# The first join and the low-rank rows put ahead of the first substitution steps in VectorE's order for the decayed-rule prompt

## The chip, the cores and the metric

The program runs on one core of a Trainium2 chip. The metric is the device time of one execution in microseconds (us); lower is better. The kernel before takes 4436.97 us, the median of three executions (4436.82 to 4441.56). Everything that follows was read from one further execution, which the hardware profiler recorded.

## What is computed

The program is one inference step of a two-layer hybrid decoder for a prompt of 1024 tokens and 64 sample tokens. The change touches one of its stages: the RWKV-7 heads over the prompt in layer 0. Per head (8 heads of width 64) the reference is a scan over tokens:

```
decay = exp(-exp(w_log));  a = sigmoid(a0 + ad @ a2);  g = sigmoid(gd) @ g2
kk = l2norm(k * k_k);      k = k * (1 + (a - 1) * k_a)
step:  sa = S @ (-kk)
       S  = S * decay + sa x (kk * a) + v x k
       y  = S @ r
```

`w_log` and `a` come from low-rank products: two narrow column groups of the input row (after a tanh for the decay) times small matrices.

## The kernel before

`rwkv_prompt` replaces the scan by a chunked form: 8 chunks (NT = 8) of 128 tokens, each with a lower triangular system per head that has to be inverted. The inverse is built in two parts. `substitute` on VectorE (lines 2876 and 2878) does the 16 x 16 diagonal blocks, all blocks and heads at once on 64 partitions, row by row: fifteen pairs of one multiply and one reduce, each longer than the last. Then three doublings on TensorE join the blocks: `product(i, q)`, a copy to SBUF on ScalarE, `join(i, q)`, and `add_join(i, q)` on VectorE (line 2888), which adds the joined part from PSUM into the inverse, for q = 0, 1 and 2.

Chunks are software-pipelined in slots t = -2 to 9, and the order of every engine's work inside a slot is written out by hand. In slot t, chunk t + 2 is prepared (`add_rkv`, `sum_k`, `add_rank`, `decays`, `keys`, `tilde`), chunk t + 1 goes through `substitute`, chunk t is joined and masked, chunk t - 1 is solved against the state and gives its output and the next state, and chunk t - 2 is scaled and stored. The names in the code: `new` is "chunk t + 2 exists", `nxt` chunk t + 1, `now` chunk t.

All instructions of an engine issue in that order; an instruction that waits for a semaphore holds up everything behind it on its engine. For what follows these chains matter:

- `add_rank(t+2)` (line 2829, two instructions) adds a bias to two low-rank products that TensorE leaves in PSUM (`lowrank`, lines 2376 and 2378). TensorE's third low-rank product (line 2381) waits for the first of these additions, because it writes the same PSUM bank. Behind it on TensorE's queue stand, in this order, `solve(t-1)` (2508), `product(t, 1)` (2452), `cumulate(t+2)` (2387 and 2390), `outputs(t-1)` (2485 to 2518), `join(t, 1)` (2471, 2473) and the second grams (2412). `product(t, 1)` also waits for `add_join(t, 0)`.
- `cumulate(t+2)` waits for `decays(t+2)` on VectorE (line 2835), and the last instruction of `keys(t+2)` on VectorE (line 2850) waits for both matmul groups of `cumulate`.
- `sum_k(t+2)` (lines 2823, 2824) waits for a square on ScalarE. Its result goes to GpSimd (`root_k`, line 2740), which comes back in `keys`. On GpSimd `level(t+1, 1)` (line 2755) stands behind `root_k` and waits for `product(t, 1)` on TensorE.
- `substitute(t+1, 1, ...)` waits for a DMA (line 2317) that SyncE issues after the gram of chunk t + 1 has been written out block by block and read back (`gather_blocks`).
- `gate_low(t+3)` (line 2805) closes a slot and waits for ScalarE (`tanh_low`), which stands at the end of ScalarE's slot.

Of the kernel before, what the change touches and what calls it, by code (L numbers as in the profile page):

```python
# [116 lines left out]
def bc(ap, axis, n):  # L117

    shape = list(ap.shape)
    new = ap.unsqueeze(axis)  # L120
    shape.insert(axis, n)
    return new.to_broadcast(shape)
# [2091 lines left out]
def rwkv_prompt(nc, C, R, prw, mixed, shift_in, scr, W, spare, mixT, state_out, shift_out):  # L2214
# [12 lines left out]
    with Phase(nc, "rw") as ph:  # L2227
# [46 lines left out]
        def has(i):  # L2274
            return 0 <= i < NT
# [4 lines left out]
        def heads(ap):  # L2280
            return ap.rearrange("p (h d) -> p h d", h=H)
# [511 lines left out]
        def _(dve):  # L2793
# [14 lines left out]
            def add_rkv(i):  # L2808
                if i:
                    dve.wait_ge(s["rk_done"], i)  # L2810
                    dve.wait_ge(s["tilded"], 4 * i)
                if i >= 4:
                    dve.wait_ge(s["s_sum"], i - 3)
                    dve.wait_ge(s["bv_done"], i - 3)
                dve.tensor_tensor(cur[:], prv[:, :V0], raw[:, :V0], ALU.add)
                dve.tensor_tensor(vv[i % 4][:], prv[:, V0:V0 + RW_W], raw[:, V0:V0 + RW_W], ALU.add)\
                    .then_inc(s["shifted"], 1)
                dve.wait_ge(s["shifted"], i + 1)
                dve.tensor_tensor(kk[:], cur[:, RW_W:], par["k_k"][:], ALU.mult).then_inc(s["kk_made"], 1)

            def sum_k(i):
                dve.wait_ge(s["kk_squared"], i + 1)
                step(dve.tensor_reduce(s8[:, i], heads(sqk[:]), AX.X, ALU.add))
                dve.tensor_scalar(m8[:, i], s8[:, i], 1e-6, None, ALU.add).then_inc(s["mk_done"], 1)

            def add_rank(i):
                for n in range(2):
                    dve.wait_ge(s["lowrank"], 3 * i + n + 1)
                    dve.tensor_tensor(za[:, n, :], PS[:, 5 - n, :], par["wa0"][:, n, :], ALU.add).then_inc(s["za_done"], 1)

            def decays(i):
                dve.wait_ge(s["zt_done"], 2 * i + 1)
                if i:
                    dve.wait_ge(s["expd"], 4 * i)
                dve.tensor_scalar(gp[:], za[:, 0, :], 0.5 * RW_DECAY, 0.5 * RW_DECAY, ALU.mult, ALU.add)\
                    .then_inc(s["logw_done"], 1)
                dve.wait_ge(s["zt_done"], 2 * i + 2)
                step(dve.tensor_scalar(za[:, 1, :], za[:, 1, :], 0.5, 0.5, ALU.mult, ALU.add))

            def keys(i):  # L2840
                dve.scalar_tensor_tensor(kf[:], za[:, 1, :], 1.0, par["k_a"][:], ALU.subtract, ALU.mult)\
                    .then_inc(s["dve_step"], 1)
                step.n += 1
                dve.wait_ge(s["kk_rooted"], i + 1)
                step(dve.tensor_tensor(heads(kk[:]), heads(kk[:]), bc(r8[:, i], 2, DH), ALU.mult))
                dve.scalar_tensor_tensor(kf[:], kf[:], 1.0, cur[:, RW_W:], ALU.add, ALU.mult).then_inc(s["kf_done"], 1)
                step(dve.tensor_tensor(bb[:], kk[:], za[:, 1, :], ALU.mult))
                dve.wait_ge(s["summed"], i + 1)
                dve.wait_ge(s["ecm_sum"], i + 1)
                dve.tensor_tensor(gp[:], PS[:, 4, :], gp[:], ALU.subtract).then_inc(s["gp_done"], 1)  # L2850
# [17 lines left out]
            def substitute(i, first, last):  # L2868

                if first == 1:  # L2870
                    dve.wait_ge(s["setup"], 3)
                    dve.wait_ge(s["sub_in"], 16 * (i + 1))
                    if i:
                        dve.wait_ge(s["x_out"], 32 * i)
                for r in range(first, last):
                    step(dve.tensor_tensor(subP[:, :r, :r], bc(subN[:, :r, r], 1, r),
                                           subX[:, :r, :r].rearrange("p j c -> p c j"), ALU.mult))
                    step(dve.tensor_reduce(subX[:, r, :r], subP[:, :r, :r], AX.X, ALU.add))
                if last == BASE:
                    dve.tensor_copy(subXT[:], subX.rearrange("p r c -> p c r")).then_inc(s["sub_done"], 1)  # L2880

            def add_join(i, q):
                for g in range(2):
                    dve.wait_ge(s["x_sum"], 2 * TOP * i + 2 * q + g + 1)
                    if q < 2:
                        x = join_columns((XX[:, 0], XX[:, 1 + i % 2]), g, 4 + q)
                        o = PS[:, 2 + g, :].rearrange("p (a q w) -> p a q w", q=2, w=2 ** (4 + q))
                        ins = dve.tensor_tensor(x, o, x, ALU.add)
                    else:
                        ins = dve.tensor_copy(group(xt(i, g))[:HB, :, HB:], group(PS[:HB, 2 + g, :GROUP * HB]))  # L2890
                    ins.then_inc(s["x_added"], 1)
# [13 lines left out]
            def centre(i):  # L2905
                dve.wait_ge(s["y_sum"], i + 1)
                step(dve.tensor_reduce(ym[:, i], heads(PS[:, 6, :]), AX.X, ALU.add))
                step(dve.tensor_scalar(ym[:, i], ym[:, i], -1.0 / DH, None, ALU.mult))
                if i:
                    dve.wait_ge(s["y_turned"], i)  # L2910
                dve.tensor_tensor(heads(y[:]), heads(PS[:, 6, :]), bc(ym[:, i], 2, DH), ALU.add).then_inc(s["centred"], 1)

            def next_state(i):
                if i + 1 < NT:
                    dve.wait_ge(s["expd"], 4 * (i + 1) + 3)
                    step(dve.tensor_tensor(ecs[:, i], ecm[:, i, :, 1], ecm[:, i + 1, :, 0], ALU.mult))
                    scale = ecs[:, i]
                else:
                    scale = ecm[:, i, :, 1]
                dve.wait_ge(s["s_sum"], i + 1)  # L2920
                for q in range(2):
                    rows = slice(q * DH, (q + 1) * DH)
                    ins = dve.tensor_tensor(S0[rows, :, rows], pairs(PS[:, 7, :])[rows, :, rows], S0[rows, :, rows],
                                            ALU.add)
                step(ins)
                dve.tensor_tensor(S0[:], S0[:], bc(scale, 2, P), ALU.mult).then_inc(s["s0_done"], 1)
# [6 lines left out]
            def scale_y(i):  # L2933
                dve.wait_ge(s["y_rooted"], i + 1)
                step(dve.tensor_tensor(heads(y[:]), heads(y[:]), bc(yr[:, i], 2, DH), ALU.mult))
                dve.wait_ge(s["gw_done"], i + 1)
                step(dve.tensor_tensor(y[:], y[:], gw[:], ALU.mult))
                dve.wait_ge(s["bv_done"], i + 1)
                dve.tensor_tensor(y[:], y[:], bv[:], ALU.add).then_inc(s["y_done"], 1)
# [5 lines left out]
            for t in slots:  # L2945
                new, nxt, now, old, gone = has(t + 2), has(t + 1), has(t), has(t - 1), has(t - 2)
                if gone:
                    scale_y(t - 2)
                if new:
                    add_rkv(t + 2)  # L2950
                if nxt:
                    substitute(t + 1, 1, 7)
                if new:
                    sum_k(t + 2)
                if now:
                    add_join(t, 0)
                if new:
                    add_rank(t + 2)
                if nxt:
                    substitute(t + 1, 7, 10)  # L2960
                if new:
                    decays(t + 2)
                    keys(t + 2)
                if nxt:
                    substitute(t + 1, 10, BASE)
                if now:
                    add_join(t, 1)
                if old:
                    centre(t - 1)
                    next_state(t - 1)  # L2970
                if now:
                    mask2(t, 0)
                if has(t + 3):
                    add_low(t + 3)
                if new:
                    tilde(t + 2)
                if now:
                    add_join(t, 2)
                    mask2(t, 1)
                    mask2(t, 2)  # L2980
                if new:
                    sum_bonus(t + 2)
                if old:
                    variance(t - 1)
                if has(t + 3):
                    gate_low(t + 3)
# [1194 lines left out]
```

## Time and profile before

| what | us |
|---|---|
| median of three executions | 4436.97 (4436.82 to 4441.56) |
| the profiled execution | 4435.05 |
| its span on the core | 4433.3 |
| `rwkv_prompt` in it | about 430 to 880 of the span |
| slots t = 2, 3, 4 (from `gate_low` to `gate_low`) | 44.9, 47.8, 47.2 |

Over the whole span TensorE is busy 87%, VectorE 51%, GpSimd 28% and ScalarE 21%, but the program is a row of stages with a barrier between them, so these shares say little of one stage. TensorE's granted clock is 0.906 of full on average. Times in rows are counted from the start of the span. In a timeline the bracket at the end of a row is the time for which the engine stood idle before it and what released it. Matmul ends are modelled by the profiler; GpSimd's lengths are rough.

### The profile page before, as it was taken

The numbers are of one execution on the slowest core, as the hardware profiler recorded it, in microseconds if no ns is written. First come the engines' busy times: TensorE is split into PE (matmuls) and PEld (weight loads), VectorE is DVE, ScalarE is ACT, GpSimd is POOL, SyncE is SP. The second block draws the span as 40 slices with busy tenths as digits, with TensorE's granted clock in tenths as the row PEclk, the third lists the DMA queues.
The fourth block names the chain that finished last, engine by engine and source line by source line (L and its number), as shares of the span: only waits on it lengthen the run. The fifth ranks groups of instructions, "written<-read, shape, count | busy, mean of one in ns | idle before, by whom it ended". The sixth has DMA issues, their size and how long they took to land. (4 is left out here: it accounts for less than half of the span.)

```text
span 4433.3 us, 64635 instructions
## 1 busy us (share of the span) xinstructions
PE 3850.3 (87%) x23996; PEld 3574.0 (81%) x23996; DVE 2240.9 (51%) x4008; ACT 939.4 (21%) x1746; POOL 1227.3 (28%) x929
## 2 busy tenths in 40 slices
PE   8997688766989889999999699776796889999996
PEld 8997477645763389999999599775785879999996
DVE  3264688343230226655656566326774266565654
ACT  2000333134332211111111222103542031111112
POOL 4221233221000123323332133214542243333321
PEclk9998789866799999999999899887887989999997
DMA  5244211031026211111110122222223121111111
GB/s 175 86 148 164 75 41 27 15 103 41 2 67 221 77 37 53 49 36 52 33 57 19 28 96 89 72 83 60 62 52 91 43 66 33 57 33 52 37 38 49
DMA packets 365128, 290.62 MB, mean 66 GB/s; under 512 B 100471, under 2 KB 325815, under 8 KB 364577
## 3 DMA queue, kind: packets, MB, share of 16 engines
q1 hardware_dynamic: 316904, 231.15, 18.0%
q10 hardware_dynamic: 48060, 57.33, 3.8%
q8 instruction: 98, 1.61, 0.1%
q14 instruction: 66, 0.54, 0.0%
HBM read 216.39 MB, written 73.99 MB: 66 GB/s over the span
## 5 line engine op out<-in xcount | busy, mean ns | idle before, releaser
L983 PE MATMUL fup_acc<-ffn_high,fup_wh 128*128 128x364 f32 (+1 forms) x2112 | 699.2, 331 | 39.4 <-POOL fup_wl L907 33.8
L984 PE MATMUL fup_acc<-ffn_low,fup_wh 128*128 128x364 f32 (+1 forms) x2112 | 697.9, 330 | 0.0
L985 PE MATMUL fup_acc<-ffn_high,fup_wl 128*128 128x364 f32 (+1 forms) x2112 | 695.7, 329 | 0.0
L983 PEld LDWEIGHTS fup_acc<-ffn_high,fup_wh 128*128 128x128 f32 x2112 | 400.1, 189 | 42.0 <-POOL fup_wl L907 32.8
L1143 DVE TENSOR_TENSOR trunk_xT<-fup_dn,trunk_xT 128x364 f32<-128x364 f32 x528 | 282.7, 535 | 245.5 <-PE fup_dn L1001 245.5
L984 PEld LDWEIGHTS fup_acc<-ffn_low,fup_wh 128*128 128x128 f32 x2112 | 400.2, 189 | 0.0
L985 PEld LDWEIGHTS fup_acc<-ffn_high,fup_wl 128*128 128x128 f32 x2112 | 400.0, 189 | 0.0
L999 PE MATMUL fup_dn<-fup_gh,fup_dh 128*128 128x364 f32 (+1 forms) x1056 | 348.3, 330 | 21.3 <-issue 21.3
L1000 PE MATMUL fup_dn<-fup_gl,fup_dh 128*128 128x364 f32 (+1 forms) x1056 | 347.3, 329 | 0.0
L1001 PE MATMUL fup_dn<-fup_gh,fup_dl 128*128 128x364 f32 (+1 forms) x1056 | 346.7, 328 | 0.0
L335 PE MATMUL p_acc<-p_wh,even_in_high 128*128 128x296 f32 (+1 forms) x936 | 281.6, 301 | 10.0 <-DVE even_in_low L374 7.4
L336 PE MATMUL p_acc<-p_wl,even_in_high 128*128 128x296 f32 (+1 forms) x936 | 281.9, 301 | 0.0
L337 PE MATMUL p_acc<-p_wh,even_in_low 128*128 128x296 f32 (+1 forms) x936 | 280.7, 300 | 0.0
L1056 ACT ACTIVATE fup_conv<-fup_hp,fup_cur 128x1024 f32<-128x1024 f32 x88 | 109.6, 1246 | 574.3 <-DVE fup_hs L1118 574.3
L1131 DVE SCALAR_TENSOR_TENSOR fup_conv<-fup_hp,fup_cur,fup_conv 128x1024 f32<-128x1024 f32 x176 | 225.4, 1281 | 3.1
L999 PEld LDWEIGHTS fup_dn<-fup_gh,fup_dh 128*128 128x128 f32 x1056 | 199.3, 189 | 21.8 <-issue 21.8
L983 PE MATMUL gqkv_acc<-odd_in_high,gqkv_wh 128*128 128x364 f32 (+1 forms) x576 | 191.3, 332 | 27.5 <-DVE odd_in_low L1086 25.0
L907 POOL TENSOR_TENSOR fup_wl<-fup_ws,fup_wh 128x1024 fp32r<-128x1024 f32 x88 | 212.3, 2413 | 7.0
L924 POOL COPY fup_cur<-ffn_taps 128x4 f32 (+1 forms) x88 | 16.4, 186 | 707.2 <-DVE fup_conv L1132 707.2
L1115 DVE TENSOR_TENSOR fup_hp<-fup_acc,fup_rs 128x364 f32<-128x364 f32 (+1 forms) x264 | 125.6, 506 | 160.6 <-PE fup_acc L985 147.1
L1000 PEld LDWEIGHTS fup_dn<-fup_gl,fup_dh 128*128 128x128 f32 x1056 | 199.9, 189 | 0.0
L1001 PEld LDWEIGHTS fup_dn<-fup_gh,fup_dl 128*128 128x128 f32 x1056 | 199.1, 189 | 0.0
(715 smaller groups left out, 8457.9 us busy)
## 6 DMA issues: line engine op xcount, KB each, us to landing
fup_ws<-in_ffn_w_up SPq DMA_DIRECT2D x88, 512.0 KB, 3.9
fup_ds<-in_ffn_w_down SPq DMA_DIRECT2D x22, 1024.0 KB, 5.9
fs_kp<-in_cache_fox_k SPq DMA_DIRECT2D x64, 256.0 KB, 3.0
fs_vp<-in_cache_fox_v SPq DMA_DIRECT2D x64, 256.0 KB
ev<-p_o ACTq DMA_DIRECT2D x104, 148.0 KB, 1.8
p_ws<-in_ev_w_in SPq DMA_DIRECT2D x12, 1184.0 KB, 6.8
qkv<-gqkv_conv ACTq DMA_DIRECT2D x24, 544.0 KB, 2.7
gqkv_ws<-in_od_w_in SPq DMA_DIRECT2D x24, 512.0 KB, 4.0
```

The source lines that it names most:

```text
L335: pe.matmul(ps, xh[:, k, cols], wh[:, b, k], start=(k == 0), stop=False)
L336: pe.matmul(ps, xh[:, k, cols], wl[:, b, k], start=False, stop=False)
L337: mm = pe.matmul(ps, xl[:, k, cols], wh[:, b, k], start=False, stop=(k == KD - 1))
L907: pool.tensor_tensor(wl[:, b], ws[:, b], wh[:, b], ALU.subtract).then_inc(low, 1)
L983: pe.matmul(ps, wh[:, b, k], xh[:, k, c0:c0 + w_], start=(k == 0), stop=False)
L984: pe.matmul(ps, wh[:, b, k], xl[:, k, c0:c0 + w_], start=False, stop=False)
L985: mm = pe.matmul(ps, wl[:, b, k], xh[:, k, c0:c0 + w_], start=False, stop=(k == KD - 1))
L999: pe.matmul(ps, dh[:, s, cols], gh[:, s, c0:c0 + w_], start=(s == 0), stop=False)
L1000: pe.matmul(ps, dh[:, s, cols], gl[:, s, c0:c0 + w_], start=False, stop=False)
L1001: mm = pe.matmul(ps, dl[:, s, cols], gh[:, s, c0:c0 + w_], start=False, stop=(s == 1))
L1131: dve.scalar_tensor_tensor(cp, hp[:, b, j:j + SEQ], cur[:, b, j:j + 1], cp, ALU.mult, ALU.add)
L1143: dve.tensor_tensor(xT[:, t, c0:c0 + w_], dn[m % 2][:, :w_], xT[:, t, c0:c0 + w_], ALU.add).then_inc(added, 1)
```

## The change

In VectorE's order of a slot, `add_join(t, 0)` and `add_rank(t+2)` now stand ahead of `substitute(t+1, ...)`, and `sum_k(t+2)` stands behind `add_rank`. The substitution's rows 1 to 9, which were two pieces (1 to 6 and 7 to 9) with the other steps between them, are one piece. No instruction is added or removed, and no other engine's order changes.

```diff
                 if new:
                     add_rkv(t + 2)
-                if nxt:
-                    substitute(t + 1, 1, 7)
-                if new:
-                    sum_k(t + 2)
                 if now:
                     add_join(t, 0)
                 if new:
                     add_rank(t + 2)
+                    sum_k(t + 2)
                 if nxt:
-                    substitute(t + 1, 7, 10)
+                    substitute(t + 1, 1, 10)
                 if new:
                     decays(t + 2)
                     keys(t + 2)
```

## Rows read from the trace of the kernel before

**Rows 1.** Busy time of each engine by stretch; columns: stretch, length, engines, PEclk, DMA share, GB/s.

```profile
591.00:636.00 45.00, 37.35 (x331) 33.70 (x329) 40.11 (x74) 15.23 (x30) 17.21 (x13) 0.96 0.18 51
636.00:684.00 48.00, 40.40 (x330) 36.87 (x330) 38.19 (x74) 15.26 (x30) 16.13 (x14) 0.89 0.17 48
...
880.00:4433.30 3553.30, 3117.33 (x18504) 2883.08 (x18504) 1749.56 (x3151) 785.54 (x1472) 971.49 (x746) 0.91 0.20 59
```

**Rows 2.** Waits of VectorE, 430 to 880 us; total us, times, longest us.

```profile
DVE rw_low L2805 <- ACT rw_low L2577: 32.8, 8, 7.5
...
DVE rw_subP L2876 <- DMA rw_subN<-rw_blocks_d: 15.6, 5, 6.0
DVE rw_gp L2850 <- PE rw_PS L2390: 15.2, 4, 5.5
```

**Rows 3.** Timeline of VectorE, slot t = 3; start us, length us, engine, line.

```profile
642.22 0.15 DVE L2876 TENSOR_TENSOR rw_subP<-rw_subN,rw_subX 64x1 f32<-64x1 f32 x1 [0.35 <-DMA rw_subN<-rw_blocks_d]
...
644.65 0.69 DVE L2823 TENSOR_REDUCE rw_s<-rw_e 128x8 f32<-128x512 f32 x1
...
645.45 1.28 DVE L2888 TENSOR_TENSOR trunk_xT<-rw_PS,trunk_xT 128x512 f32<-128x512 f32 x2
646.65 1.28 DVE L2829 TENSOR_TENSOR rw_za<-rw_PS,rwt_wa 128x512 f32<-128x512 f32 x2
...
649.47 0.43 DVE L2835 TENSOR_SCALAR rw_gp<-rw_za 128x512 f32<-128x512 f32 x1
...
652.20 0.69 DVE L2847 TENSOR_TENSOR rw_za<-rw_kk,rw_za 128x512 f32<-128x512 f32 x1
657.48 0.69 DVE L2850 TENSOR_TENSOR rw_gp<-rw_PS,rw_gp 128x512 f32<-128x512 f32 x1 [4.59 <-PE rw_PS L2390]
...
666.60 1.27 DVE L2888 TENSOR_TENSOR trunk_xT<-rw_PS,trunk_xT 128x512 f32<-128x512 f32 x2
```

**Rows 4.** Timeline of TensorE, slot t = 3.

```profile
643.17 1.02 PE L2378 MATMUL rw_PS<-rwt_wa,rw_lowT 128*128 128x512 f32 x2
647.39 1.13 PE L2381 MATMUL rw_PS<-rwt_g,rw_lowT 128*128 128x512 f32 x2 [3.19 <-DVE rw_za L2829]
...
655.06 1.14 PE L2387 MATMUL rw_PS<-rw_gp,rw_cen 128*128 128x512 f32 x2
...
666.79 1.16 PE L2412 MATMUL rw_PS<-trunk_xT,rw_bkT 64*128 64x128 f32 x16
```

**Rows 5.** Timeline of TensorE, slots t = 1 and t = 2.

```profile
553.71 2.08 PE L2381 MATMUL rw_PS<-rwt_g,rw_lowT 128*128 128x512 f32 x2 [4.17 <-DVE rw_za L2829]
...
602.16 1.12 PE L2381 MATMUL rw_PS<-rwt_g,rw_lowT 128*128 128x512 f32 x2 [2.81 <-DVE rw_za L2829]
...
606.69 1.02 PE L2387 MATMUL rw_PS<-rw_gp,rw_cen 128*128 128x512 f32 x2
```

**Rows 6.** TensorE busy and granted clock (PEclk) by stretch, t = 2 and 3.

```profile
602.20:609.70 7.50, 7.50 (x56) 1.00 0.03 13
647.40:657.50 10.10, 10.10 (x50) 0.66 0.00 1
```

**Rows 7.** Timeline of VectorE, slots t = 0, 1 and 6.

```profile
507.07 0.15 DVE L2876 TENSOR_TENSOR rw_subP<-rw_subN,rw_subX 64x1 f32<-64x1 f32 x1 [4.12 <-DMA rw_subN<-rw_blocks_d]
...
548.55 0.15 DVE L2876 TENSOR_TENSOR rw_subP<-rw_subN,rw_subX 64x1 f32<-64x1 f32 x1 [2.99 <-DMA rw_subN<-rw_blocks_d]
...
782.20 0.15 DVE L2876 TENSOR_TENSOR rw_subP<-rw_subN,rw_subX 64x1 f32<-64x1 f32 x1 [6.04 <-DMA rw_subN<-rw_blocks_d]
...
798.67 0.69 DVE L2888 TENSOR_TENSOR trunk_xT<-rw_PS,trunk_xT 128x512 f32<-128x512 f32 x1 [1.09 <-PE rw_PS L2473]
```

**Rows 8.** Timeline of VectorE (DVE), then of GpSimd (POOL), t = -1 and 0.

```profile
476.75 1.12 DVE L2835 TENSOR_SCALAR rw_gp<-rw_za 128x512 f32<-128x512 f32 x1
...
518.00 1.75 DVE L2847 TENSOR_TENSOR rw_za<-rw_kk,rw_za 128x512 f32<-128x512 f32 x1
...
475.01 2.58 POOL L2755 TENSOR_TENSOR rw_NL<-trunk_xT,rw_upper 128x512 f32<-128x512 f32 x2
```

## The prediction

> **What bounds the kernel now.** I read the busy time by stretch first, to find the stage and to see what it is worth. The change acts only in `rwkv_prompt`, about 450 of 4433 us; the 3553 us behind it run the same code [rows 1]. Inside, a slot takes 44.9 to 47.8 us, and VectorE is busy for 40.1 of 45 us in slot t = 2 and for 38.2 of 48 in slot t = 3 [rows 1]. So the slots are bound by VectorE's order plus its waits, and the question is which waits the new order removes. VectorE's waits over the stage name three that matter [rows 2]: the one for ScalarE at the end of a slot (32.8 us in 8), the one for the DMA in front of the substitution (15.6 us in 5) and the one of line 2850 for `cumulate` (15.2 us in 4). The first stays: what it waits for is a chain that VectorE itself starts late in the slot, and nothing of that moves. The timelines then show what stands behind the other two.
>
> The DMA wait is 0.35 us in slot 3 [rows 3], 4.12, 2.99 and 6.04 in slots 0, 1 and 6 [rows 7], and what is left of the sum, 2.1, in slot -1. Slots 2, 4 and 5 have none.
>
> The wait for `cumulate` is 4.59 us in slot 3 [rows 3], and TensorE's timeline shows why. It finishes the second low-rank product at 644.2, stands idle for 3.19 us until VectorE's first `add_rank`, and needs 7.7 us from line 2381 (647.39) to line 2387 (655.06) [rows 4]. In slot 2 the same idle time is 2.81 us, and the same stretch takes 4.5 us (602.16 to 606.69) [rows 5]. The difference is the clock: granted 1.00, so 2.4 GHz, in slot 2, and 0.66 in slot 3, most of it at 1.2 GHz [rows 6]. Slot 2 has no wait at line 2850. So the 15.2 us are a cost of the clock, 3.2 us of matmul time after an idle stretch, in slots 1, 3 and 4 (5.5, 4.6, 4.3), and a short wait (0.8) in slot -1.
>
> **The pieces.** From rows 3, start to start: steps 1 to 6 take 2.43 us (642.22 to 644.65), `sum_k` 0.80, `add_join` 1.20, `add_rank` 1.20, steps 7 to 9 take 1.62 (647.85 to 649.47), `decays` with `keys` to the end of line 2847 3.42 (649.47 to 652.89), and from line 2850 to the next join 9.12 (657.48 to 666.60). Nothing is added or removed, so in a slot without waits the order changes nothing by itself. Moved are 3.2 us (join, rank, `sum_k`) to the front of 4.05 us (steps 1 to 9). No DMA and no other queue is moved past.
>
> **The new order in slot 3, at full clock.** VectorE is ready at 641.87 (642.22 less the wait). The join's matmuls are done by then or a few tenths later: TensorE starts the low-rank product behind them before 643.17 [rows 4]. Join to 643.1. The two low-rank products end at about 643.3 (estimate, one product of 0.9 us earlier) and 644.2, so `add_rank` waits for TensorE where it never did: its halves run 643.3 to 643.9 and 644.2 to 644.8, a new wait of 0.55 us in all. `sum_k` ends at 645.6, steps 1 to 9 at 649.7. TensorE starts line 2381 at 644.2, 3.2 us earlier, and is through `product(t, 1)` 4.5 us later, at 648.7.
>
> Now GpSimd. It starts `level` when the first half of that product is done, about 648, and runs two instructions. Slot -1 shows what happens beside it: with line 2755 on GpSimd from 475.01, line 2835 takes 1.12 us on VectorE instead of 0.43; in slot 0 line 2847 takes 1.75 instead of 0.69 [rows 3, 8]. That is 0.7 to 1.1 per GpSimd instruction, 1.4 to 2.1 for two. In slots 1, 3 and 4 VectorE idled through it before, so it cost nothing; when the wait goes, this comes back. In slots 0, 2 and 5 it was paid already. I take 1.4 (steps 7 to 9 are short, as in slot -1) and keep 2.1. The Trainium skill, SBUF — State Buffer, "Who interferes with whom", says that a VectorE instruction with two inputs in SBUF and a GpSimd one that reads SBUF exclude each other while a reduce never takes part. It speaks against this change, since it moves more two-input steps under GpSimd; the rows agree in kind, and by the rule the full length of both (2.6 us) could be lost per slot, 1.2 more than I take.
>
> So `decays` starts at 651.1, its result is out at 651.5, and line 2850 is reached at 654.5. TensorE, ready at 648.7, waits from there to 651.5. **The idle stretch on TensorE has not gone: it has moved from in front of line 2381 (3.19 us) to in front of line 2387 (2.8 us).** From there TensorE needs 11.7 us to its next grams (655.06 to 666.79 [rows 4]), so 663.3; VectorE reaches the join at 663.6 and its second half, which is what needs TensorE's last matmul, at 664.2. That leaves a margin of 0.9 us. Before it was 666.60: a gain of 3.0 in this slot, 2.6 of it clock and 0.4 cover.
>
> **The sum at full clock.** Slot -2: there is no substitution, `sum_k` only moves behind `add_rank` and in front of `decays`, and GpSimd's root for `keys` starts later: a loss of 0.8 (0 to 1.0). Slot -1: the wait of 2.1 is covered, but the low-rank product comes late there (TensorE at half clock); gain 1.0 (0 to 2.1). Slot 0: VectorE is ready at 502.95 (507.07 less the wait), the moved 3.2 us fit under the 4.12 of the DMA: gain 3.5 (3.2 to 3.8). Slot 1: TensorE idles from 549.5 [rows 5], so the low-rank products end there, `add_rank` ends at 550.2 and `sum_k` at 551.0, while the DMA landed at 548.55 [rows 7]: of 3.2 only 0.75 is cover, with 0.6 less contention 1.3; and 5.5 less 2.0 of clock, 3.5; together 4.8. Slot 2: 0.55 lost, 0.6 less contention (1.4 for 2.0), 0. Slot 3: 3.0. Slot 4: no cover; 4.3 less 2.0, 2.2 (4.3 being what is left of 15.2). Slot 5: 0, as slot 2. Slot 6: the join of 1.2 goes under the 6.04 us of the DMA, and TensorE, which gets `x_added` earlier, is less late for the next join (1.09 of wait [rows 7]): 2.0 (0 to 2.3). Slot 7 has neither substitution nor new chunk: 0. Sum: -0.8 + 1.0 + 3.5 + 4.8 + 0 + 3.0 + 2.2 + 0 + 2.0 = 15.7.
>
> **The clock again.** Idle stretches of 2.8 to 4.2 us in front of line 2381 halved the clock in three of five slots (1 to 5) [rows 5, 6]. The new one of 2.8 us is of the same size, and I expect the same: about three of five. The price of one is the same 3.2 us of matmul time, less the margin of 0.9: 2.3 to 2.4 us, now as a wait of the second join (line 2888) for `join(t, 1)`. Three times 2.4 is 7.2. 15.7 - 7.2 = 8.5. The Trainium skill, TensorE: Matmul & The Clock Gate, "What's actually happening", says that the half clock is the default and activity releases it; which idle stretches cost it depends by its account on their place against the chip's own timing, which fits 2.81 us without and 3.19 us with a drop.
>
> Against the profiled execution, 4435.05 (span 4433.3 and 1.75 around it), this gives 4426.5. The median of the runs is 1.9 higher, as it would be if ordinary runs lose one drop more than the profiled one; the changed kernel's median then lies between 4426.5 and 4428.4. **I forecast 4427**, with 4422 to 4432 as this case's own range (two to four drops, contention 1.4 or 2.1).
>
> **Rivals.**
> A, the clock stays up: TensorE's idle time is short enough, or split, and no slot after the change drops. 4435 - 15.7 = 4419. For it: 2.8 us left the clock at 1.00 in slot 2 [rows 5, 6]. Against it: 3.19 us did not. Chance 0.2.
> B, every slot drops: five times 2.4 is 12, the gain is 3.7 and the time 4431 to 4433: covers are won (7.4 us), and what the clock cost before is paid at the new place. For it: all five slots now have the same idle stretch. With it goes the case that the covers of slots -1 and 6 fail. Chance 0.25.
> C, slower: a drop at the new place lasts longer than the old one. Then the whole chain behind line 2387 is slow, with `outputs` and `join(t, 1)` in it. All of it at 7.7 / 4.5 would be 11.7 x 0.7 = 8.2 more, less 0.9, so up to 7.3 a slot; it decides from 15.7 / 5 = 3.1 a slot. At 4.1 in five slots, 20.5 - 15.7 = 5 us slower, 4440 (at most 4456). For it: outputs and join had full clock in most slots, since the drop ended before them. Chance 0.07.
> D, the change does nothing that can be seen, since the waits only change their names (line 2850 into line 2829 and line 2888): 4435 to 4437. Against it: the DMA waits of 4.12 and 6.04 have nothing of TensorE behind them. Chance 0.05.
> The forecast has the remaining 0.43.
>
> **How the numbers follow.** A measurement of this kernel tells about 0.2% from no change, 8.9 us, so faster means under 4428.1. A, and two thirds of the forecast's case, and little of B: 0.2 + 0.29 + 0.03 = 0.52. Slower 0.06. Same 0.42. The range from 4418 to 4436 takes in A, the forecast and B, and leaves out C and most of D.
>
> **What would show it.** In the changed trace: the DMA wait in front of line 2876 gone or under 0.5 us in every slot, and in slot 6 some 4 us of it at the join (line 2888) instead; a wait of a few tenths at line 2829 for lines 2376 and 2378; TensorE idle under 0.3 us in front of line 2381 and 2 to 3 us in front of line 2387; granted clock near 1.00 from line 2381 to 2387 in slots 1 to 5; where it falls behind that, a wait of 1 to 3 us at the second join and little at line 2850; the slots 44.5 to 45 us long without a drop and 47 with one. I am wrong if the second join waits in slots at full clock (the margin of 0.9 is not there), or if steps 1 to 9 take much over 5.5 us beside GpSimd.

## The result, and the profile after

The changed kernel takes 4454.28 us (median of 20 runs, 4437.5 to 4471.7) against 4441.32 us of the kernel before in its 20 runs (4427.98 to 4451.92): ratio 1.0034, 95% interval 1.0024 to 1.0043. It is slower by 13 us between the medians, 15 us by the ratio, where 10 us less was forecast, and lies outside the range. The profiled execution of the changed kernel took 4453.19 us, with a span of 4451.5; that is 18.2 us more span than before.

The slots show where. A slot is counted from one `gate_low` (line 2805) to the next; the last column runs from the end of slot 4 to the last state update (line 2923), near the end of the stage.

| us | slot -2 | slot -1 | slot 0 | slot 1 | slot 2 | slot 3 | slot 4 | rest |
|---|---|---|---|---|---|---|---|---|
| before | 24.1 | 35.0 | 42.6 | 49.4 | 44.9 | 47.8 | 47.2 | 136.4 |
| after | 24.1 | 34.1 | 40.5 | 49.1 | 51.1 | 51.1 | 51.1 | 143.0 |
| difference | 0.0 | -1.0 | -2.1 | -0.4 | +6.3 | +3.3 | +3.9 | +6.7 |

The sum is 16.7 us; 1.5 us of the span's 18.2 are lost ahead of the stage, in code that is the same. The slots without a chunk t - 1 (-2 to 0) behave about as the cover of the DMA waits promised. From slot 2 on the kernel settles into a period of 51.1 us, which four of these rows show (VectorE's timeline; start, length, engine, line; in brackets the idle time before the instruction and its releaser):

```profile
588.37 1.09 DVE L2805 TENSOR_SCALAR rw_low<-rw_low 128x128 f32<-128x128 f32 x1 [3.41 <-ACT rw_low L2577]
...
639.47 1.09 DVE L2805 TENSOR_SCALAR rw_low<-rw_low 128x128 f32<-128x128 f32 x1 [3.41 <-ACT rw_low L2577]
...
690.61 1.09 DVE L2805 TENSOR_SCALAR rw_low<-rw_low 128x128 f32<-128x128 f32 x1 [3.41 <-ACT rw_low L2577]
...
741.70 1.09 DVE L2805 TENSOR_SCALAR rw_low<-rw_low 128x128 f32<-128x128 f32 x1 [3.40 <-ACT rw_low L2577]
```

VectorE's waits over 430 to 900 us (total, times, longest) say what became of the waits. Those of [rows 2] are gone: 15.6 us for the DMA are 0.2, 15.2 us at line 2850 are 4.5. In their place the joins wait for TensorE, 50.6 us in 18 waits; the kernel before had 21.6 in 7 (the first row here), nearly all of it in slots 6 and 7, where both kernels have it. Of the 50.6 us, 24 are waits of the second join in slots 1 to 5.

```profile
DVE trunk_xT L2888 <- PE rw_PS L2473: 21.6, 7, 12.3
...
DVE trunk_xT L2888 <- PE rw_PS L2473: 50.6, 18, 12.3
DVE rw_low L2805 <- ACT rw_low L2577: 31.4, 8, 6.6
...
DVE rw_gp L2850 <- PE rw_PS L2390: 4.5, 6, 0.8
...
DVE rw_za L2829 <- PE rw_PS L2378: 2.9, 8, 1.0
DVE rw_za L2829 <- PE rw_PS L2376: 2.6, 7, 0.9
...
DVE rw_subP L2876 <- DMA rw_subN<-rw_blocks_d: 0.2, 1, 0.2
```

Slot t = 3 on VectorE, which answers to [rows 3]. Ready after line 2819 at 646.09, it does join, rank, `sum_k` and steps 1 to 9, then `decays` at 655.85:

```profile
646.09 1.28 DVE L2888 TENSOR_TENSOR trunk_xT<-rw_PS,trunk_xT 128x512 f32<-128x512 f32 x2
647.67 0.69 DVE L2829 TENSOR_TENSOR rw_za<-rw_PS,rwt_wa 128x512 f32<-128x512 f32 x1 [0.30 <-PE rw_PS L2376]
648.53 0.69 DVE L2829 TENSOR_TENSOR rw_za<-rw_PS,rwt_wa 128x512 f32<-128x512 f32 x1 [0.17 <-PE rw_PS L2378]
...
649.95 0.15 DVE L2876 TENSOR_TENSOR rw_subP<-rw_subN,rw_subX 64x1 f32<-64x1 f32 x1
...
652.38 1.34 DVE L2876 TENSOR_TENSOR rw_subP<-rw_subN,rw_subX 64x49 f32<-64x49 f32 x1
...
653.99 0.99 DVE L2876 TENSOR_TENSOR rw_subP<-rw_subN,rw_subX 64x64 f32<-64x64 f32 x1
...
655.85 0.43 DVE L2835 TENSOR_SCALAR rw_gp<-rw_za 128x512 f32<-128x512 f32 x1
...
660.00 0.69 DVE L2850 TENSOR_TENSOR rw_gp<-rw_PS,rw_gp 128x512 f32<-128x512 f32 x1 [0.74 <-PE rw_PS L2390]
...
672.97 0.69 DVE L2888 TENSOR_TENSOR trunk_xT<-rw_PS,trunk_xT 128x512 f32<-128x512 f32 x1 [3.82 <-PE rw_PS L2473]
674.76 0.69 DVE L2888 TENSOR_TENSOR trunk_xT<-rw_PS,trunk_xT 128x512 f32<-128x512 f32 x1 [1.09 <-PE rw_PS L2473]
```

GpSimd's `level` beside steps 7 and 8 (a multiply of 49 elements takes 1.34 us, and one of 64 takes 0.99 instead of 0.26):

```profile
652.36 2.49 POOL L2755 TENSOR_TENSOR rw_NL<-trunk_xT,rw_upper 128x512 f32<-128x512 f32 x2 [0.63 <-PE rw_PS L2452]
```

TensorE in the same slot, to be read against [rows 4]. Line 2381 now starts without idle time, and `solve` and `product(t, 1)` run through at 4.7 us. But the idle time is back in front of line 2387, 3.31 us, and from 656.42 to the second grams at 674.65 it takes 18.2 us instead of 11.7:

```profile
648.41 1.13 PE L2381 MATMUL rw_PS<-rwt_g,rw_lowT 128*128 128x512 f32 x2
...
656.42 1.94 PE L2387 MATMUL rw_PS<-rw_gp,rw_cen 128*128 128x512 f32 x2 [3.31 <-DVE rw_gp L2835]
...
674.65 1.16 PE L2412 MATMUL rw_PS<-trunk_xT,rw_bkT 64*128 64x128 f32 x16
```

The granted clock of these stretches (TensorE busy, PEclk): 1.00 in the stretch from line 2381, 0.62 or 0.63 in the stretch behind line 2387 in slots 2 to 5, that is 2.4 GHz and, for some 13.7 of the 18.2 us, 1.2 GHz. Such a stretch at 1.2 GHz is called a drop below. In the kernel before the half clock lay between lines 2381 and 2387 [rows 6], and `outputs` and `join` behind them ran at 2.4 GHz (the first row, slot 3 of the kernel before). In slots 2 to 5 of the changed kernel the drop begins within half a microsecond of the end of the idle stretch, every 51.1 us in the same place; in slot 1 it begins 1.7 us behind it and lasts 10.2 us.

```profile
655.50:666.80 11.30, 11.30 (x99) 1.00 0.01 2
...
605.30:623.50 18.20, 18.19 (x98) 0.62 0.03 8
648.40:653.10 4.70, 4.70 (x35) 1.00 0.67 275
656.40:674.60 18.20, 18.18 (x98) 0.62 0.03 9
707.50:725.70 18.20, 18.15 (x98) 0.62 0.04 8
758.60:776.90 18.30, 18.26 (x100) 0.63 0.03 8
```

### The profile page after: what moved, and what is told of

The parts are those of the page before. It is cut to its first block and busy times, and to the rows that moved or that the text cites. A ratio compares the mean times of both kernels' runs of the same rounds, so it can differ in the third digit from the quotient of the medians.

```text
span 4451.5 us, 64627 instructions
## 1 busy us (share of the span) xinstructions
PE 3879.6 (87%) x23996; PEld 3602.4 (81%) x23996; DVE 2247.7 (50%) x4008; ACT 939.3 (21%) x1746; POOL 1224.5 (28%) x929
## 3 DMA queue, kind: packets, MB, share of 16 engines
q1 hardware_dynamic: 316904, 231.15, 17.9%
```

## The experiments

Each kernel was timed in five rounds against the kernel before. Theory 1 is the clock: TensorE's idle stretch now stands directly in front of `outputs` and `join(t, 1)`, the clock falls there for up to 13.7 us in slots 1 to 5, and VectorE waits at the second join. Theory 2 is the order itself: the new waits at line 2829 and the substitution beside GpSimd cost VectorE what the slots lost. "Stage" below is from the first `gate_low` to the last state update in the profiled execution; 427.3 us in the kernel before, 444.0 in the changed one. It is a number of one execution, and so are the slots; the ratio compares all timed executions.

| kernel | ratio to before | 95% interval | stage, us | slots 1 to 4, us |
|---|---|---|---|---|
| changed | 1.0034 | 1.0024 to 1.0043 | 444.0 | 49.1 51.1 51.1 51.1 |
| fill_after | 0.9971 | 0.9954 to 0.9989 | 422.0 | 44.9 47.5 47.4 45.3 |
| fill_one | 1.0033 | 1.0016 to 1.0049 | 447.1 | 49.1 51.1 51.1 51.1 |
| level_late | 0.9991 | 0.9976 to 1.0006 | 423.0 | 43.6 44.0 50.5 48.6 |
| decays_early | 0.9969 | 0.9953 to 0.9986 | 416.2 | 45.2 46.9 45.6 46.8 |
| decays_early_fill | 0.9975 | 0.9956 to 0.9995 | 421.6 | 46.5 45.6 46.9 47.8 |
| decays_early_level_late | 0.9952 | 0.9929 to 0.9976 | 410.2 | 44.8 44.0 44.0 45.2 |
| fill_before | 0.9971 | 0.9956 to 0.9987 | 423.3 | 45.8 44.8 45.0 46.9 |
| join_only | 0.9967 | 0.9951 to 0.9982 | 420.2 | 48.3 44.8 49.3 46.0 |
| rank_only | 0.9997 | 0.9981 to 1.0014 | 434.0 | 52.7 46.6 48.4 48.5 |
| join_level_late | 0.9979 | 0.9957 to 1.0000 | 419.5 | 44.4 44.6 48.1 47.2 |
| join_fill | 0.9946 | 0.9925 to 0.9968 | 414.6 | 44.7 44.8 44.8 47.0 |

**fill_after: the changed order, the idle stretch filled.**

```diff
+            def keep_busy(n):
+                for _ in range(n):
+                    pe.matmul(PS[:, 6, :], ident[:], par["g2"][:], start=True, stop=True)
...
+                if new and old:
+                    keep_busy(3)
                 if new:
                     cumulate(t + 2)
```

> The changed kernel plus three matmuls (identity times the g2 weights, into a PSUM bank that is free then, result never read) on TensorE in front of cumulate in every slot that has a chunk t + 2 and a chunk t - 1. VectorE's order is that of the changed kernel. Theory 1 (the loss is the clock: TensorE idles 3.3 us in front of line 2387 and then runs 13.7 us at 1.2 GHz, in slots 2 to 5): idle time in front of line 2387 falls to under 1 us, the granted clock from there to the join stays at 1.00, line 2387 to the next grams takes 11.7 us and not 18.2, the waits of the second join (line 2888, q = 1) fall from 3.8 + 1.1 us a slot to under 0.5, and a slot takes 45 to 46 us instead of 51.1: some 25 to 32 us less than the changed kernel, so 12 to 18 us less than the kernel before, ratio 0.996 to 0.997. Theory 2 (the order itself costs: the new waits at line 2829 and the substitution's steps beside GpSimd): slots stay near 51 us and the time near that of the changed kernel, ratio 1.003 or more, since the added matmuls only fill idle time.

Measured 0.9971. The rows (line 2387 is 2392 here, 2888 is 2895, 2476 is 2481): line 2392 follows 0.75 us of idle time, the stretch from there to the join has its full clock, and the joins wait for 29.7 us in all, none of it at the second join of slots 1 to 5.

```profile
599.25 1.10 PE L2392 MATMUL rw_PS<-rw_gp,rw_cen 128*128 128x512 f32 x2 [0.75 <-DVE rw_gp L2842]
...
593.50:609.00 15.50, 14.75 (x110) 1.00 0.05 22
641.90:658.00 16.10, 15.36 (x115) 1.00 0.01 4
...
DVE trunk_xT L2895 <- PE rw_PS L2478: 29.7, 11, 12.3
```

VectorE's order is exactly that of the changed kernel, with its waits at line 2829 and its steps beside GpSimd, and TensorE has more to do, not less. The loss is gone and 0.6% with it. This is the run that decides for theory 1, and fill_one, which adds one such matmul and gains nothing, shows that added matmuls by themselves don't help. It fell short of the 45 to 46 us in two slots: drops of 13.7 and 10.2 us (slots 2 and 3) begin later in the slot, behind the 1.9 us of idle time in front of line 2476, where they cost less.

**fill_one: a third of the filling.**

```diff
-                    keep_busy(3)
+                    keep_busy(1)
```

> As fill_after, but one added matmul (0.9 us) in front of cumulate instead of three. It cuts the idle time of 3.31 us to about 2.4. If any shorter idle time will do, as the 2.76 to 2.81 us that left the clock alone in two slots of the kernel before suggest: drops in at most two of the slots 2 to 5, slots of 46 to 49 us, ratio 0.997 to 1.000. If what matters is that TensorE is idle at all before the long run of outputs and join: drops of 13.5 us in at least four slots, ratio 1.001 or more.

Measured 1.0033, slots of 51.1 us: the second branch. The idle stretch is 2.45 us in every slot, shorter than any that stands in front of line 2381 in the kernel before in slots 1 to 5 (2.76 to 4.17), and yet the clock falls in all five, in slots 2 to 5 to 0.63 over the stretch.

```profile
607.17 1.96 PE L2392 MATMUL rw_PS<-rw_gp,rw_cen 128*128 128x512 f32 x2 [2.45 <-DVE rw_gp L2842]
...
607.10:625.40 18.30, 18.23 (x98) 0.63 0.03 8
658.20:676.50 18.30, 18.22 (x98) 0.63 0.04 9
```

So the length alone was the wrong measure: 2.45 us in front of line 2387 were followed by a drop each time. In front of line 2381 the length didn't decide either. In the kernel before 2.81 us (slot 2) and 2.77 us (slot 5) left the clock alone, while 2.76 us in slot 4, in the same place with the same work behind it, were followed by a drop:

```profile
694.78 1.12 PE L2381 MATMUL rw_PS<-rwt_g,rw_lowT 128*128 128x512 f32 x2 [2.76 <-DVE rw_za L2829]
...
741.93 1.12 PE L2381 MATMUL rw_PS<-rwt_g,rw_lowT 128*128 128x512 f32 x2 [2.77 <-DVE rw_za L2829]
...
694.80:703.10 8.30, 8.30 (x36) 0.59 0.02 8
742.00:749.00 7.00, 7.00 (x52) 1.00 0.01 2
```

**level_late: GpSimd's part.**

```diff
-                if nxt:
-                    level(t + 1, 1)
                 if new:
                     bonus(t + 2)
+                if nxt:
+                    level(t + 1, 1)
```

> The changed kernel with one edit on GpSimd: level(t + 1, 1) stands behind bonus(t + 2) instead of in front of it, so it no longer runs beside the substitution's steps 7 to 9. Theory 1 (the idle time of TensorE in front of line 2387 brings the clock down, and 1.85 us of its 3.31 are VectorE's steps 7 to 9 held up by GpSimd: 3.47 us in slot 3 of the changed kernel against 1.62 before): steps 7 to 9 take 1.6 us, the idle time in front of line 2387 falls to about 1.5 us, the drops of 13.5 us right behind it go, slots take 45 to 48 us, time 5 to 15 us below the kernel before (ratio 0.9965 to 0.999). Theory 2 (GpSimd's share is unimportant, the order alone does it): slots stay above 50 us, ratio 1.002 or more.

Measured 0.9991 (0.9976 to 1.0006): the changed kernel's loss is gone, a gain over the kernel before is not certain. The idle stretch is 1.48 us in all five slots. In slots 1 and 2 no drop follows it, and they take 43.6 and 44.0 us, the shortest seen up to then. In slots 3, 4 and 5 drops of 13.7, 10.2 and 13.7 us follow, where theory 1 had expected none.

```profile
594.65 1.10 PE L2387 MATMUL rw_PS<-rw_gp,rw_cen 128*128 128x512 f32 x2 [1.48 <-DVE rw_gp L2835]
...
638.68 1.10 PE L2387 MATMUL rw_PS<-rw_gp,rw_cen 128*128 128x512 f32 x2 [1.48 <-DVE rw_gp L2835]
...
594.70:606.50 11.80, 11.80 (x100) 1.00 0.00 1
638.70:657.00 18.30, 18.30 (x100) 0.63 0.03 9
689.20:706.00 16.80, 16.80 (x102) 0.70 0.04 9
```

So 1.83 us of the 3.31 were GpSimd's (how long its `level` held up steps 7 to 9), and without them TensorE is at an edge where the same stretch is followed by a drop in three slots of five.

**decays_early: VectorE releases `cumulate` sooner.**

```diff
                 if nxt:
-                    substitute(t + 1, 1, 10)
+                    substitute(t + 1, 1, 7)
                 if new:
                     decays(t + 2)
+                if nxt:
+                    substitute(t + 1, 7, 10)
+                if new:
                     keys(t + 2)
```

> The changed kernel with decays(t + 2) between the substitution's steps 6 and 7 on VectorE instead of behind step 9: join, rank, sum_k, steps 1 to 6, decays, steps 7 to 9, keys. Line 2387 on TensorE is then released about 1.6 us and the contention with GpSimd (1.4 us) earlier. Theory 1 (clock): the idle time in front of line 2387 falls from 3.3 us to under 1 us, the drop behind it goes, slots take 44.5 to 46 us, the time is 12 to 20 us below the kernel before, ratio 0.9955 to 0.9975, with nothing but an order changed. Theory 2 (the order of join, rank and substitution costs): all that is still there, so slots of 50 us or more and a ratio of 1.002 or more.

Measured 0.9969, with nothing changed but VectorE's order. The idle stretch in front of line 2387 is 0.95 us in every slot, and no drop follows it. It has moved once more, to 2.5 us in front of `product(t, 2)` (line 2454), which waits for the second join:

```profile
594.39 1.10 PE L2387 MATMUL rw_PS<-rw_gp,rw_cen 128*128 128x512 f32 x2 [0.95 <-DVE rw_gp L2835]
...
609.75 1.97 PE L2454 MATMUL rw_PS<-trunk_xT 64*64 64x64 f32 x16 [2.50 <-DVE trunk_xT L2888]
```

Drops of 6.8 to 13.7 us do begin around there (two of them just before the idle time ends), but the matmuls that run slowly then have time to spare: slots of 45.2 to 46.9 us.

**decays_early_fill: and that stretch filled too.** Two added matmuls, into bank 0, in front of `product(t, 2)`.

```diff
                     grams2(t, 0)
+                    keep_busy(2)
                     product(t, 2)
```

> decays_early plus two added matmuls (result never read) on TensorE in front of product(t, 2). In decays_early the idle time has moved on, to 2.5 us in front of line 2454, and drops of 6.5 to 14 us start behind it. Theory 1: with that stretch filled to under 1 us the drops there become 3.5 us or none, slots take 45 us in place of 45.6 to 46.9: 2 to 6 us less than decays_early, ratio to the kernel before 0.9955 to 0.9965. If the place of the idle time late in the slot costs nothing anyway: same as decays_early, 0.997.

Measured 0.9975 (0.9956 to 0.9995), not distinguishable from decays_early (0.9969). The idle time in front of line 2454 is 0.6 us or none, but drops of 3.4 to 13.7 us still begin behind the 1.9 us in front of line 2476, where TensorE waits for ScalarE. The second branch: filling this late stretch bought nothing that can be seen.

**decays_early_level_late: both orders together** (the two diffs above, on VectorE and on GpSimd).

> decays_early (decays between the substitution's steps 6 and 7) and level_late (on GpSimd, level behind bonus) together, an order and nothing else. Theory 1 (no idle stretch in front of outputs and join, no drop of 13.5 us): idle time in front of line 2387 at most 1 us; slots without a drop of 43.6 to 44 us, as two slots of level_late had, and none of 50; 3 to 8 us less than decays_early, ratio to the kernel before 0.995 to 0.9965. If the idle stretch of TensorE that is left anywhere in the slot (in front of product(t, 2), now longer) brings long drops too: 0.998 to 1.000.

Measured 0.9952 (0.9929 to 0.9976), slots of 44.8, 44.0, 44.0 and 45.2 us. In front of line 2387 there is no idle stretch of 0.6 us or more in slots 1 to 5. By the ratio it beats the kernel before by some 21 us (19 between the medians), without an instruction more. Against the changed kernel that makes about 0.8%, an estimate from the two ratios. The interval overlaps that of decays_early, so the step from 0.9969 to 0.9952 is not shown by itself.

**fill_before: the kernel before, its own idle stretch filled.** Three such matmuls in front of line 2381, in the slots that have a chunk t - 1. The wait in front of them is the one that `solve` makes a little later.

```diff
+                if fill:
+                    pe.wait_ge(s["u0_out"], i - 2)
+                    for _ in range(3):
+                        pe.matmul(PS[:, 6, :], ident[:], par["g2"][:], start=True, stop=True)
                 pe.wait_ge(s["za_done"], 2 * i + 1)
```

> The kernel before plus the same three matmuls on TensorE between the second and the third low-rank product (line 2381), where it idles 2.8 to 4.2 us. Theory 1 (clock): line 2381 to line 2387 takes 4.5 us in every slot from 2 on instead of 7.7 in two or three of them, the waits at line 2850 of 4.3 to 5.5 us go, all slots from 2 to 5 take 45 us; 6 to 9 us less than the kernel before, ratio 0.998 to 0.9985. Theory 2 (the order): slots 2 to 5 stay at 44.9 to 47.8 us as they were, ratio 1.000.

Measured 0.9971 (0.9956 to 0.9987), a little more of a gain than expected (0.998 to 0.9985), though the interval takes that in. TensorE's idle time in front of line 2381 (2385 here) is 0.2 to 1.5 us in slots 1 to 5, no drop stands between it and `cumulate`, and of the waits at line 2850 only 0.8 us is left.

```profile
598.68 1.12 PE L2385 MATMUL rw_PS<-rwt_g,rw_lowT 128*128 128x512 f32 x2 [0.18 <-DVE rw_za L2833]
...
689.31 1.13 PE L2385 MATMUL rw_PS<-rwt_g,rw_lowT 128*128 128x512 f32 x2 [1.07 <-DVE rw_za L2833]
```

This confirms the reading of the kernel before on which the prediction rested: its 15.2 us at line 2850 were mostly a cost of the clock.

**join_only: the first half of the change.**

```diff
+                if now:
+                    add_join(t, 0)
                 if nxt:
                     substitute(t + 1, 1, 7)
                 if new:
                     sum_k(t + 2)
-                if now:
-                    add_join(t, 0)
                 if new:
                     add_rank(t + 2)
```

> One part alone: the kernel before with only add_join(t, 0) moved ahead of the substitution's first steps; sum_k and add_rank stay behind step 6. Theory 1 (clock): TensorE's idle time stays in front of line 2381 (2.8 to 3.3 us) and none appears in front of line 2387, so drops as in the kernel before, slots 2 to 5 of 45 to 48 us, covers of 1.2 us in slots 0, 1 and 6: 0 to 5 us less than before, ratio 0.999 to 1.000. Theory 2 (the early join or the late substitution costs): a part of the 13 us is lost here already, ratio 1.001 or more.

Measured 0.9967, a gain of 0.33% where 0 to 0.1% was expected. The stage is 7.1 us shorter. Covers are part of it (the DMA waits fall from 15.6 to 4.1 us), and the drops were kinder, 11.0 us at line 2850 instead of 15.2. How much of the difference to the expected size is due to either is open, and the profile can't settle it: its span is 17.9 us shorter than that of the kernel before, and only 7.1 of them lie in the stage. The other 10.8 lie in code that is the same.

```profile
DVE rw_gp L2850 <- PE rw_PS L2390: 11.0, 3, 5.5
...
DVE rw_subP L2876 <- DMA rw_subN<-rw_blocks_d: 4.1, 2, 2.1
```

**rank_only: the second half.**

```diff
+                if new:
+                    add_rank(t + 2)
                 if nxt:
                     substitute(t + 1, 1, 7)
                 if new:
                     sum_k(t + 2)
                 if now:
                     add_join(t, 0)
-                if new:
-                    add_rank(t + 2)
```

> The other part alone: the kernel before with only add_rank(t + 2) moved ahead of the substitution's first steps; sum_k and add_join(t, 0) stay behind step 6. product(t, 1) on TensorE still waits for the join, so TensorE's 3 us of idle time are split: about 1 us in front of product(t, 1) and 2 us or less in front of line 2387. Theory 1 (one long idle stretch in front of the matmuls of outputs and join costs the clock): no drops of 13.5 us, ratio 0.996 to 0.999. Theory 2 (moving the rank forward is what costs): ratio 1.001 or more.

Measured 0.9997 (0.9981 to 1.0014): no difference, where 0.996 to 0.999 was expected. TensorE's idle time is split, 1.87 us in front of `product(t, 1)` and nothing above 0.6 in front of line 2387 from slot 2 on, but the clock falls at the 1.87 us in every slot from 2 to 5 (for 3.4 to 6.8 us, in three of them just before the idle time ends). In slot 1, of 52.7 us, 2.23 us of idle time are left in front of line 2387, and a drop of 13.7 us follows them, as in the changed kernel. And VectorE, with nothing between, waits at line 2829 for the first low-rank product, 12.1 us in all, up to 3.2 at once, which the join ahead of it had hidden in the changed kernel:

```profile
555.93 1.37 PE L2387 MATMUL rw_PS<-rw_gp,rw_cen 128*128 128x512 f32 x2 [2.23 <-DVE rw_gp L2835]
...
604.77 3.48 PE L2452 MATMUL rw_PS<-trunk_xT,rw_NL 128*128 128x128 f32 x16 [1.87 <-issue]
...
DVE rw_za L2829 <- PE rw_PS L2376: 12.1, 7, 3.2
```

So neither half alone is what makes the changed kernel slow. The longest idle time in front of line 2387 in every slot takes both together: only when the join has released `product(t, 1)` early and the rank rows have released line 2381 early is TensorE through with them 3.3 us before `decays`.

**join_level_late and join_fill: the cheap order with each remedy.** The diff of join_only with that of level_late:

> join_only (the first join ahead of the substitution, the rank rows where they were) and level_late together. TensorE's idle time stays in front of line 2381, where solve and product(t, 1) follow it. Theory 1: no drop of 13.5 us behind line 2387; VectorE's keys lose the 2 us that GpSimd's level held them up, so slots without a drop of 43 to 44 us; ratio to the kernel before 0.994 to 0.9965. If GpSimd's place matters only where it lengthens the idle stretch: as join_only, 0.9967.

and with that of fill_before:

> join_only plus the three matmuls (result never read) of fill_before in front of line 2381. Theory 1: both gains, of the covered DMA waits and of the clock between lines 2381 and 2387: all slots from 1 on at 44.5 to 45.5 us, 3 to 6 us less than join_only, ratio 0.9945 to 0.996. If the drops are just moved to later idle stretches of the slot: as join_only or fill_before, 0.997.

join_level_late measured 0.9979 (0.9957 to 1.0000), no better than join_only and short of the 0.994 to 0.9965 of its theory 1; its two slots without a drop behind line 2381 take 44.4 and 44.6 us, not 43 to 44. join_fill measured 0.9946 (0.9925 to 0.9968), the lowest median ratio, with slots of 44.7 to 44.8 us and one of 47.0, where a drop of 13.7 us begins behind 1.9 us of idle time in front of line 2476. It needs useless matmuls for it; decays_early_level_late comes as near without.

## Why the prediction was wrong, point by point

- **What bounds the kernel** was read rightly. fill_before shows that the waits at line 2850 were a cost of the clock, and join_only and the changed kernel's slots -1 and 0 that the DMA waits could be covered.
- **The pieces and the new order** held to a few tenths. In slot 3, counted from when VectorE is ready: `sum_k` ends after 3.86 us (3.7 forecast), the waits at line 2829 are 0.47 (0.55), line 2381 starts without idle time, and the idle stretch reappears in front of line 2387, as was written.
- **Contention with GpSimd** was put at 1.4 us with 2.1 as the bound. Steps 7 to 9 took 3.47 us instead of 1.62, so 1.85, and steps 1 to 9 took 5.9 where more than 5.5 was named as a sign of being wrong. That made the idle stretch 3.31 us instead of 2.8. What the Trainium skill says in SBUF — State Buffer, "Who interferes with whom", pointed this way: the reduces beside `level` kept their 0.20 us, two of the two-input multiplies did not, and 1.85 us were lost, less than the 2.6 that the prediction drew from the rule. level_late shows the weight of that term, since it alone takes the time back to that of the kernel before.
- **Covers.** Slot -2: 0.0 instead of a loss of 0.8, which the wait at the slot's end took up. Slot -1: 1.0 as forecast. Slot 0: 2.1 instead of 3.5; three masks waited for TensorE at half clock, 2.2 us where it had been 0.8. Slot 6: 2.5 (2.0 forecast), counted at line 2907, which comes once a slot.
- **The clock is the step that failed**, in both of its factors. How many: three drops of five slots were assumed, because idle stretches "of the same size" had given three. There were five, in slots 1 to 5, in step with the slots from slot 2 on. The prediction set 2.81 us without a drop against 3.19 us with one; the 2.76 us with a drop in slot 4 and the 2.77 us without one in slot 5 were in the same trace, and size doesn't tell those apart. How much: the price was taken from the old place, 3.2 us of matmul time less the margin of 0.9, so 2.4. At the new place the drop lasts 13.7 us in slots 2 to 5 instead of 7 to 10, all the matmuls under it are on the chain to the second join, and line 2387 to the grams takes 18.2 us instead of 11.7: 6.5 us, of which 6.3 arrived in the slot (51.1 against 44.9). Measured against the forecast without drops, slots 1 to 5 lost 4.4, 6.3, 6.3, 6.1 and 6.3 us (slot 5 counted at line 2907), 29.4 where 7.2 was forecast; some 3 us more went in slots -2 to 0 and from slot 6 on, taken together. 15.7 less 29.4 less 3 gives the 16.7 us by which the stage is longer.
- **The margin of 0.9 us** was not refuted: at full clock the second join does not wait (fill_after, slots 1 to 5).
- **The rivals.** What happened is rival C: a drop at the new place that lasts longer, with the waits at the second join; its bound of 7.3 us a slot is near the 6.3 measured, its upper end of 4456 near 4454. It got 0.07, because drops had ended ahead of `outputs` in the kernel before. But those had begun earlier, in front of other work; nothing in that trace showed one that began at line 2387.

Not settled is why a drop lasts 13.7 us at the one place and 7 at the other, why 2.45 us suffice where 2.81 did not, and why of 2.76 and 2.77 us in one place only the first did. TensorE is busy all through both. What follows the idle time differs (`solve` and `product` at the old place, `cumulate`, `outputs` and `join` at the new), but no run changed that alone, and the place of the drops in time differs as well.

## What to carry to other kernels

When an order takes an idle stretch from in front of one group of instructions, ask where it goes, since the engine's work is the same: it lands in front of the next thing that waits, and if the clock falls there, the matmuls behind it set the price, so cost them at both clocks and do not take the price from the old place. Release the engine's next dependence at the same time as the first (here `decays` with the rank rows), and keep another engine's work that holds up the steps that lead to it (here GpSimd's `level`) away from them. A loss that comes from the clock is told from one of the order by a run that fills the idle stretch with matmuls nobody reads.

## What the runs showed of the hardware

- Two to three idle microseconds in a busy TensorE can be followed by up to 13.7 us at 1.2 GHz. In front of line 2387: 3.31 us (changed) and 2.45 us (fill_one) were followed by a drop in five slots of five, 1.48 us (level_late) in three of five, 0.95 and 0.75 us (decays_early, fill_after) in none of ten. In front of line 2381 2.76 us were followed by one and 2.77 us not (kernel before). The Trainium skill, TensorE: Matmul & The Clock Gate, "What's actually happening", has activity release the clock; that drops come behind idle time, and not where it was filled, agrees, and the rows show besides that a busy TensorE can stay at half clock for 13.7 us.
- The drops locked to the loop: 51.1 us in three consecutive slots of two different kernels (changed and fill_one) that differ by a matmul. At full clock such a slot takes about 45 us (44.9 in fill_after); in these two kernels only slot 1, at 49.1 us, lay between.
- Runs of one kernel lay 20 to 46 us apart between lowest and highest, and a profile of one execution can't rank orders that differ by less. decays_early_level_late took 4429.9 in its profiled execution, while its median is 4422.4. Much of this has nothing to do with the edits: outside the stage, where the code is the same, the profiled executions of these kernels took from 3995 us (join_only) to 4018 us (decays_early_level_late).
